# Router logits taken from the un-normed residual inside the out-projections, with the norm's factor applied per token afterwards

### What does this kernel compute?

```python
x = x + g1 * mixer(h)                                    # out-projection, residual
h2 = rmsnorm(x, norm_ffn_g) * (1.0 + sc2) + sh2          # one factor per token, a gain and a shift per channel
g_logit = h2 @ grp_w + grp_b                             # 4 groups
e_logit = (h2 @ exp_w + exp_b).reshape(n, 4, 8)          # 8 experts in each
...                                                      # best group, its best two experts, sort by expert
yb = (silu(x_blk @ w_gate[e]) * (x_blk @ w_up[e])) @ w_down[e]
```

### What does the change do?

The gain and the norm's factor commute with the product over channels except that the gain is per channel and the factor per token. So the router's weights are multiplied by the gain (one copy for tokens, one for context in layer 0), the product is taken with X itself, and each token's logits are multiplied by its factor after the turn. The shift's part, shift times weights, and the router's bias are one row of 36 numbers, added last. The weight copies and the row are made after out-projection tile 1; the logits of tiles 0 to 5 are taken after tiles 4, 5 and 6, those of tiles 6 and 7 behind the last. H is now made in two halves within VectorE's routing chain, and every transpose of H stands after the product of the expert rows. The router's weights, and layer 0's first modulation piece and an expert weight, are loaded earlier.

```diff
@@ def sp_fourier
-        for j in range(8, 10):
-            job(j)
+        job(8)
+        e.wait_ge(*ps.filled("f_y", 0, 3))
+        router_load(e, 0)
+        job(9)
@@ def pe_fourier (pe_attention alike with layer 1)
+            if m == 1:
+                pe_router_shift(e, 0)
+            if m >= 4 and m < 7:
+                pe_logits(e, 0, m - 4)
@@ def dve_fourier (dve_attention alike)
+            if m == 2:
+                dve_router_weights(e, 0)
@@ def sp_moe
         fixed(0, 1, 2)
+        if l == 0:
+            e.wait_ge(*ps.filled("f_y", 512, 3))
+        mod_load(0)
+        fixed(0, 0)
         e.wait_ge(*act_stage.of(("f", "at")[l]))
...
-        mod_load(0)
-        fixed(0, 0)
         for u in (1, 2, 3):
             mod_load(u)
...
+    def pe_router_shift(e, l):
...
+        for r in range(len(chunks(M.T))):
+            for kt in range(8):
+                m = e.matmul(o[:, 36 * r:36 * r + 36], mod(l, 3, kt, r).broadcast_to([128, 128]), M.wr[:, 64 * kt:64 * kt + 36],
+                             kt == 0, kt == 7)
+        m.then_inc(*ps.fill("r_c", l))
+
+    def dve_router_weights(e, l):
...
+        dve_gains(e, ("hm", l), l, 3, "nffn")
+        e.wait_ge(*ps.filled("r_c", l))
+        for r, (a, n) in enumerate(chunks(M.T)):
+            t, w = a // 128, n // 128
+            i = e.tt(M.cb.rearrange("p (t n) -> p t n", n=36)[:, t:t + w], ps.ap("r_c", l)[:, None, 36 * r:36 * r + 36].broadcast_to(
+                [128, w, 36]), M.rb[:, None, :].broadcast_to([128, w, 36]), ADD)
...
+            i = e.tt(by_kt(M.ws[a]), by_kt(M.wr), AM[:, r:16:2][:, :, None].broadcast_to([128, 8, 64]), MUL)
+        i.then_inc(*dve_step.up("router_weights", l))
+
+    def pe_logits(e, l, j):
...
+            for kt in (2 * j, 2 * j + 1):
+                e.wait_ge(*(ps.emptied("f_o", kt, a) if l == 0 else ps.emptied("at_o", kt)))
+                h = 64 * (kt % 2)
+                m = e.matmul(o[h:h + 64, 0:n], M.ws[a][:, 64 * kt:64 * kt + 64], X(kt, a, n), j == 0, j == 3)
...
@@ def pe_router
         if l == 0:
-            pe_mod_pieces(e, 1)
-        for i in range(3):
-            rows(i)
-
+            pe_mod_pieces(e, 0)
         e.wait_ge(*dve_step.of(l, "aa"))
...
-        rows(3)
+        if l == 0:
+            pe_mod_pieces(e, 1)
         o = ps.take("r_p", l)
...
-        for i in range(4, NT):
+        for i in range(NT):
             rows(i)
@@ def act_router
+        for a, n in chunks(M.T):
+            e.wait_ge(*ps.filled("r_l", l, a))
+            e.copy(M.lt[:, a:a + n], ps.ap("r_l", l, a)[:, 0:n]).then_inc(*ps.empty("r_l", l, a))
+        act_norm(e, (st_f, st_at)[l])
...
+        shift(0, 1, 2, 3)
         if l == 0:
             mod_row(e, M.mod, 0)
...
             mod_row(e, M.mod, 1)
+        shift(4, 5, 6, 7)
@@ def dve_router
+        def scale(*kts):
+            for kt in kts:
+                for r, (a, n) in enumerate(chunks(M.T)):
+                    e.wait_ge(*root_there(st, a))
+                    e.stt(H(kt, a, n), X(kt, a, n), AM[:, 2 * kt + r:2 * kt + r + 1], root(st, a, n), MUL, MUL).then_inc(
+                        *root_taken(st, a, kt == 7, h_scaled, ("hm", l), kt, a))
+        dve_norm(e, st)
+        e.wait_ge(*inverse.of(st.name))
         e.wait_ge(*ps.filled("r_t", l))
-        e.copy(M.LG, ps.ap("r_t", l)[:, 0:36 * NT]).then_inc(*ps.empty("r_t", l))
+        e.tt(L3, ps.ap("r_t", l)[:, 0:36 * NT].rearrange("p (t n) -> p t n", n=36), bc(small[:, 0:NT, None], 36), MUL).then_inc(
+            *ps.empty("r_t", l))
         e.wait_ge(*ps.emptied("r_t", l))
+        go(e.tt(M.LG, M.LG, M.cb[:, 0:36 * NT], ADD))
...
         go(e.tt(w2, M.m2, M.m1, SUB), l, "w2")
+        scale(0, 1, 2, 3)
...
         go(e.ts(rows[:, 128:160], p32(k("iota"))[:, 0:32], p32(k("p")), ALU.is_ge, ov, MUL), l, "by_expert")
+        scale(4, 5, 6, 7)
@@ def pe_moe
-        pe_norm(e, (st_f, st_at)[l])
-        pe_turn_over(e, ("m", l), (4, 1)[l])
+        pe_logits(e, l, 3)
+        pe_norm_sum(e, (st_f, st_at)[l])
+        pe_router_turn(e, l)
+        pe_norm_root(e, (st_f, st_at)[l])
+        pe_turn_over(e, ("m", l), 2)
         pe_router(e, l)
```

More of the change, by code:

```diff
@@ L1041, in __init__ @@
             sm = lambda n: s(NT * n).rearrange("p (t n) -> p t n", n=n)
-            self.rb, self.LG = s(1), s(NT * 36)
+            self.LG = s(NT * 36)
             self.L3 = self.LG.rearrange("p (t n) -> p t n", n=36)
@@ L1057, in __init__ @@
             self.oe = self.ex[:, 128:160]
-            assert s.at <= SLOT
+            assert s.at <= SLOT - 600
+            self.rb, self.cb = scr[:, SLOT - 552:SLOT - 516], scr[:, SLOT - 516:SLOT - 300]
             s.at = SLOT
             self.w1, self.w2, self.hst = sm(1), sm(1), s(2048)
-            self.lt = self.hst[:, 0:self.T]
+            self.wr, self.lt = slot(2, 3584, 512), slot(2, 2560, self.T)
+            self.ws = {0: slot(2, 2048, 512), 512: self.wr} if l == 0 else {0: self.wr}
             self.rt, self.rw, self.rn = s(48).bitcast(U32), s(48).bitcast(U32), s(48).bitcast(U32)
@@ L1070, in __init__ @@
             u = Scratch(at)
-            self.oa, self.wr = [u(NT * 128) for _ in range(2)], u(512)
+            self.oa = [u(NT * 128) for _ in range(2)]
             self.ob = scr[:, 0:2 * NT * 47]
@@ L1149, in sp_moe @@
         e.wait_ge(*ps.filled((st_f, st_at)[l].name, "sum"))
-        e.dma(M.wr.rearrange("p (k n) -> p k n", k=8), I["router_w"][l]).then_inc(*router_in.up(l, "w", by=16))
-        e.dma(M.rb, I["router_b"][l]).then_inc(*router_in.up(l, "b", by=16))
-        mod_load(0)
-        fixed(0, 0)
         for u in (1, 2, 3):
@@ L1191, in pe_mod_pieces, with router_load @@
             wr.done(("mod_piece", u, half), "mod", 1, u, by=None if half else pe_step)
-    def pe_router(e, l):
+    def router_load(e, l):
+        M = moes[l]
+        e.dma(M.wr.rearrange("p (k n) -> p k n", k=8), I["router_w"][l]).then_inc(*router_in.up(l, "w", by=16))
+        e.dma(M.rb, I["router_b"][l]).then_inc(*router_in.up(l, "b", by=16))
+    def pe_router_shift(e, l):
+        M = moes[l]
+        o = ps.take("r_c", l)
+        e.wait_ge(*ps.ready("r_c", l))
+        e.wait_ge(*router_in.of(l, "b"))
+        e.wait_ge(*dve_step.of("mod_b", ("rest", "last")[l]))
+        for r in range(len(chunks(M.T))):
[3 more added lines that the diff above has]
+        m.then_inc(*ps.fill("r_c", l))
@@ new lines, in dve_router_weights @@
+    def dve_router_weights(e, l):
+        M = moes[l]
+        dve_gains(e, ("hm", l), l, 3, "nffn")
[4 more added lines that the diff above has]
+                [128, w, 36]), M.rb[:, None, :].broadcast_to([128, w, 36]), ADD)
+        i.then_inc(*ps.empty("r_c", l))
+        e.wait_ge(*dve_step.of(("hm", l), "am"))
+        by_kt = lambda x: x.rearrange("p (k n) -> p k n", n=64)
+        for r, (a, n) in enumerate(chunks(M.T)):
+            i = e.tt(by_kt(M.ws[a]), by_kt(M.wr), AM[:, r:16:2][:, :, None].broadcast_to([128, 8, 64]), MUL)
+        i.then_inc(*dve_step.up("router_weights", l))
@@ new lines, in pe_logits @@
+    def pe_logits(e, l, j):
+        M = moes[l]
+        for a, n in chunks(M.T):
+            if j == 0:
+                ps.take("r_l", l, a, hold=True)
+                e.wait_ge(*ps.ready("r_l", l, a))
+                e.wait_ge(*dve_step.of("router_weights", l))
+            o = ps.ap("r_l", l, a)
+            for kt in (2 * j, 2 * j + 1):
+                e.wait_ge(*(ps.emptied("f_o", kt, a) if l == 0 else ps.emptied("at_o", kt)))
+                h = 64 * (kt % 2)
+                m = e.matmul(o[h:h + 64, 0:n], M.ws[a][:, 64 * kt:64 * kt + 64], X(kt, a, n), j == 0, j == 3)
+            if j == 3:
+                m.then_inc(*ps.fill("r_l", l, a))
+                ps.release("r_l", l, a)
@@ L1194, in pe_router, with pe_router_turn @@
+    def pe_router_turn(e, l):
         M = moes[l]
         NT, T = M.NT, M.T
[L1196 to L1207, removed]
@@ L1215, in pe_router @@
         m.then_inc(*ps.fill("r_t", l))
+    def pe_router(e, l):
+        M = moes[l]
+        NT, T = M.NT, M.T
         def rows(i):
+            e.wait_ge(*h_ready.of(("hm", l), 7))
             for q in range(2):
@@ L1267, in act_router, with shift @@
         NT = M.NT
+        for a, n in chunks(M.T):
+            e.wait_ge(*ps.filled("r_l", l, a))
+            e.copy(M.lt[:, a:a + n], ps.ap("r_l", l, a)[:, 0:n]).then_inc(*ps.empty("r_l", l, a))
+        act_norm(e, (st_f, st_at)[l])
+        def shift(*kts):
+            for kt in kts:
+                for r, (a, n) in enumerate(chunks(M.T)):
+                    e.wait_ge(*root_took((st_f, st_at)[l], a, kt == 7, h_scaled, ("hm", l), kt, a))
+                    i = e.activation(H(kt, a, n), H(kt, a, n), ACT.Identity, bias=mod(l, 3, kt, r))
+                i.then_inc(*h_ready.up(("hm", l), kt))
+        shift(0, 1, 2, 3)
         if l == 0:
             mod_row(e, M.mod, 0)
[L1270 to L1275, removed]
             mod_row(e, M.mod, 1)
+        shift(4, 5, 6, 7)
```

(23 more changed lines are left out.)

### What did one profiled run look like?

One profiled execution on the slowest core, in us unless ns is written; L12 is line 12 of the kernel. 1 busy time (PEld: TensorE's weight loads), 2 busy tenths in 40 slices (PEclk: granted clock), 3 DMA queues, 4 the chain that ended last, 5 costly groups with the idle time before them and its releaser, 6 DMA issues.

```text
span 3061.5 us, 37460 instructions
## 1 busy us (share of the span) xinstructions
PE 2858.5 (93%) x16026; PEld 1996.1 (65%) x16026; DVE 1057.8 (35%) x2100; ACT 754.4 (25%) x1311; POOL 486.1 (16%) x499
## 2 busy tenths in 40 slices
PE   7989899989969999979999998999999889999997
PEld 5778756455438766765555445888865656788886
DVE  5983310100044344321000006243265554432334
ACT  4142211111132154311111114222211164331323
POOL 0000133322200044123332320000033051000000
PEclk9999899999989999989999998999999899999998
DMA  8513999999942232379999984232411201332321
GB/s 291 191 45 131 369 378 408 414 410 408 397 178 69 71 124 83 124 280 393 414 414 416 417 346 153 83 110 83 151 35 43 100 2 56 96 110 83 110 78 54
DMA packets 140364, 621.56 MB, mean 203 GB/s; under 512 B 13967, under 2 KB 94991, under 8 KB 106528
## 3 DMA queue, kind: packets, MB, share of 16 engines
q0 software_dynamic: 40160, 403.75, 32.5%
q1 hardware_dynamic: 98880, 210.35, 19.9%
q10 hardware_dynamic: 1152, 4.98, 0.4%
HBM read 612.73 MB, written 29.36 MB: 210 GB/s over the span
## 4 chain that ended last, share of the span: by engine, by line
PE 74%; DMA 14%; DVE 6%; ACT 2%; issue 2%; POOL 1%; SPq 0%; DVEq 0%; PEldq 0%; POOLq 0%; PEld 0%; ACTq 0%
PE ps L91 71%; DMA ring<-in_exp_up,wix 9%; PE ps L94 3%; DMA hT<-in_exp_up,wix 2%; DVE scr L113 2%; ACT hT L97 1%; DMA ring<-in_w_in_ab 1%; DVE xT L113 1%; DMA ring<-in_exp_down,wix 1%; DVE scr L105 1%; DVE scr L116 0%; SPq L131 0%; DVE hT L113 0%; DMA hT<-yrows 0%; POOL yrows L138 0%
## 5 line engine op out<-in xcount | busy, mean ns | idle before, releaser
L91 PE MATMUL ps<-ring_r 128*128 128x512 f32 (+1 forms) x2688 | 768.6, 372 | 6.7 <-DVE hT_r L105 4.6
L91 PEld LDWEIGHTS ps<-ring_r 128*128 128x128 f32 x2688 | 489.7, 188 | 114.2 <-issue 19.3
L91 PE MATMUL ps<-hT_r,ring_r 128*128 128x512 f32 (+1 forms) x1256 | 467.9, 373 | 0.0
L91 PE MATMUL ps<-ring,scr 128*64 128x512 f32 (+4 forms) x1984 | 441.9, 537 | 19.6 <-DMA ring<-in_exp_up,wix 10.2
L105 DVE TENSOR_TENSOR scr<-scr,ps 64x512 f32<-64x512 f32 (+1 forms) x76 | 52.4, 690 | 751.9 <-ACT scr L97 434.7
L91 PE MATMUL ps<-scr_r,ring_r 128*128 128x512 f32 x1312 | 306.7, 390 | 0.3 <-issue 0.3
L91 PEld LDWEIGHTS ps<-ring,scr 128*64 128x64 f32 (+2 forms) x1984 | 163.1, 143 | 212.3 <-issue 199.0
L91 PEld LDWEIGHTS ps<-scr_r,ring_r 128*128 128x128 f32 x1312 | 246.3, 188 | 52.3 <-issue 0.5
L91 PEld LDWEIGHTS ps<-hT_r,ring_r 128*128 128x128 f32 x1256 | 236.7, 188 | 40.9 <-issue 0.5
L105 DVE TENSOR_TENSOR ring_r<-ring,ring_r 128x2048 fp32r<-128x2048 f32 (+1 forms) x102 | 225.3, 2231 | 99.1 <-ACT ring_r L101 98.8
L101 ACT ACTIVATE ring_r<-ring 128x2048 fp32r<-128x2048 f32 (+1 forms) x102 | 186.4, 1835 | 208.1 <-DMA ring<-in_ffn_w 142.4
(11 more groups left out here) (163 smaller groups left out, 3091.1 us busy)
## 6 DMA issues: line engine op xcount, KB each, us to landing
ring<-in_ffn_w SPq DMA_DIRECT2D x66, 1024.0 KB, 5.5
ring<-in_mod_w SPq DMA_DIRECT2D x12, 2048.0 KB, 8.5
ring<-in_mod_w SPq DMA_DIRECT2D x24, 1024.0 KB, 5.5
ring<-in_exp_up SPq DMA_DIRECT2D x4, 2048.0 KB, 8.0
ring<-in_exp_down SPq DMA_DIRECT2D x4, 2048.0 KB, 9.7
ring<-in_exp_gate SPq DMA_DIRECT2D x4, 2048.0 KB, 12.7
ring<-in_w_in SPq DMA_DIRECT2D x4, 2048.0 KB, 8.2
ring<-in_w_cd SPq DMA_DIRECT2D x6, 1024.0 KB, 5.7
```

Of the source, the lines that this page charges most:

```text
L91: return self.real.matmul(o, l, r, start=start, stop=stop) if self.real else Quiet()
```

### What were the times without the change?

| what | value |
|---|---|
| median of 3 runs | 3075.58 us |
| profiled execution, its span | 3063.27 us, 3061.5 us |
| TensorE busy, mean granted clock | 93% of the span, 0.965 |
| VectorE, ScalarE busy | 35%, 25% |
| layer 0: last out-projection matmul ends, first expert matmul starts | 288.15, 344.41 us |
| layer 0: sums of squares over channels on TensorE | 288.26 to 292.4 us |
| layer 0: counts read by VectorE, copy of the expert rows' product | 317.26, 322.10 us |
| layer 1: last out-projection matmul ends, first expert matmul starts | about 1287.1, 1331.17 us |
| layer 1: counts read, copy of the expert rows' product | 1308.84, 1313.36 us |

### What was expected?

Gapless TensorE in the out-projection, then a serial chain from norm through VectorE routing to the gather, were taken as bounds. Layer 0 losing 4.5 us and layer 1 gaining 1 made 3.5 slower, 3079 us; range 3068 to 3090.

### Faster or slower?

Run time stayed within half a per cent, up by 0.25%.

Over 20 runs of each kernel the changed one takes 3081.09 us (median, 3074.42 to 3089.01) and the one before 3075.32 (3064.79 to 3080.73): ratio 1.0025, 95% interval 1.0016 to 1.0035, so 7.7 us slower (4.9 to 10.8). The profiled execution of after took 3083.78 us.

What follows compares the result with a forecast made beforehand.

Steps and rivals of the forecast that it cites:

- layer 1: Layer 1: last matmul to first reduce 15.9 becomes 5.6, less 4.7 added before; 8 scalings give back 4.5; gain about 1 us.
- the front of the chain and the out-projection: Layer 0: 14.7 us saved between last out-projection matmul and first routing reduce; 4.0 and 4.0 added on full TensorE before it.
- the scaling inside VectorE's chain: Layer 0: scaling of h, 16 operations in 8.62 us, stands inside VectorE's routing chain; 1.3 fills waits, 7.3 is lost.
- all 48 row transposes and 4 us of modulation work stand ahead of the row-number products; they would end 4 us behind VectorE: Layer 0, TensorE: 5.7 us of transposes and 4 us of modulation precede the row-number products, which end 4 us behind VectorE.
- The rival: Layer 0's modulation weights arrive late ahead of in-order row products, adding 8 us: 3087 us; slower by over 0.3%: chance 0.23.

### Why the total was right and its parts were not

The forecast was 3.5 us slower, no real change: 4.5 lost in layer 0, 1 gained in layer 1. Measured were 7.7 us (4.9 to 10.8), inside its range. Both layers were off, and in opposite directions: layer 0 lost more, layer 1 gained more or at least lost nothing. That the total lies as near as it does is in part luck.

**The main cause.** Layer 0's expert stage starts 12.4 us later in the trace. 8.5 of it are work put into the out-projection, which is TensorE without a gap; 3.8 are lost in the routing behind it, where 13 us were saved and 16.8 given back. The stage behind is fed by DMA that is 95 to 96% busy, and the later start finds no more weights loaded (22.7 MB for 22.9). With the change in layer 1 alone the kernel took 0.9988 of the time before (0.9975 to 1.0001), where the whole change takes 1.0025: layer 0 carries all of the loss, 7 to 11 us by difference (each give or take some 5, from the two intervals). That it lies there is shown by that run; how it splits into out-projection and routing is read from the trace, with one support: the small products of the shift, made three times, lengthened layer 0's out-projection by 13.6 us and the kernel by 23.7. For the routing's part there is no such support.

The forecast's sum for layer 0 was 14.7 saved at the front, less 8.0 for the out-projection, 7.3 for the scaling and 4 for the row-number products, so 4.5 lost. The traces have 12.95, 8.5, 7.1 and 6.0, then 3.7 for rows that land late: 12.4 lost in all. So its terms were nearly right, 2 us short on the products, and one term was missing.

**Right: the front of the chain and the out-projection.** 14.7 us saved from the out-projection's end to the first routing reduce on VectorE were forecast, 12.95 came: the turn of the logits took 2.75 us, at a granted clock of 0.50, instead of the 1.50 counted. The out-projection was to grow by 8.0 and grew by 8.5. How much of the saving is the algebra's stays open: before, an 8.00 us load of modulation weights stood in this front of the chain, and the change issues it earlier.

**Right: the scaling inside VectorE's chain.** From the first reduce to the copy of the expert rows' product 11.31 us became 18.40, which is 7.1 for 7.3 forecast. Work of 8.6 us (two blocks of 4.29), put into a chain that one engine works off nearly without waits, cost 7.1.

**Failed: "all 48 row transposes and 4 us of modulation work stand ahead of the row-number products; they would end 4 us behind VectorE".** Counted from the copy of the expert rows' product they started 6.0 us later: 48 transposes took 7.51 us and not twice 2.84 (their first 4.46 us ran at a granted clock of 0.52, the rest at 1.00), and they began only behind ScalarE's second half of the shifts. The mean granted clock of the routing stretch, from the out-projection's end to the first expert matmul, fell from 0.82 to 0.67, and TensorE, part of whose work had moved forward, was busy for 45.87 of 60.10 us instead of 47.05 of 56.20. The Trainium skill, "TensorE: Matmul & The Clock Gate", Part 1: The HAM clock gate, says that the default state is the throttled one and that activity releases it, and that idleness brings it back; these numbers agree. But the step also failed as a reason: with the modulation pieces moved behind these products, the row numbers came some 4 us earlier, the first expert matmul stayed at 59.6 us behind the out-projection (60.08 with the change), and the kernel ran at 1.0031 (1.0014 to 1.0048), no better than 1.0025.

**Missed: the rows themselves.** The forecast took the row numbers for the gather's releaser. It was the landing of the last block of rows, 3.7 us of new wait, as every transpose now starts only after the last of the shifts. With all scalings in one block and rows turned earlier the wait was gone and the first expert matmul came 56.40 us behind the out-projection instead of 60.08; the time, 1.0019 (1.0006 to 1.0031) against 1.0025, doesn't resolve so small a step.

**Missed: the gather's start isn't the end.** The sum stopped at the row numbers. In layer 0, with weights queued beside it, the gather that follows took 6.90 us before and 4.64 in another trace of the same code, 7.64 after, and 8.30, 8.72 and 11.60 in three variants of the change; in layer 1 it took 3.5. So the 0.7 us between before and after mean nothing, and only the 11.60, in the run with the modulation pieces moved, stands out. The Trainium skill, "DMA: Bandwidth & Descriptors", Queues, rings and completion order, says that an engine goes round between the queues that have work for it, packet by packet; a gather that is longer beside bulk loads agrees. With 2 MB of expert weights moved behind the gather the first expert matmul came 4.6 us sooner with 2.7 MB less loaded, and the kernel took 1.0041 (1.0027 to 1.0054). An accounting made afterwards, which no run tested, takes the delay of layer 0's first expert matmul counted from the out-projection's start, 2.6 us for each MB less loaded by then, and -3.7 where layer 1 was changed:

| kernel | delay, bytes, layer 1 | sum, us | measured, us |
|---|---|---|---|
| the change | 12.4 + 0.5 - 3.7 | 9.2 | 7.7 (4.9 to 10.8) |
| all of H scaled at once, rows turned earlier | 8.6 + 0.5 - 3.7 | 5.4 | 5.8 (1.8 to 9.5) |
| modulation pieces behind the row-number products | 11.9 - 0.3 - 3.7 | 7.9 | 9.5 (4.3 to 14.8) |
| shift products three times (5.0 more in layer 1) | 23.2 + 0.6 - 3.7 + 5.0 | 25.1 | 31.4 (22.8 to 40.3) |
| weight behind the gather | 7.7 + 7.5 - 3.7 | 11.5 | 12.6 (8.3 to 16.6) |
| kernel before, weight behind the gather | 0.0 + 4.4 | 4.4 | 3.1 (0.3 to 5.8) |

The intervals are wide, each delay is from one trace, where the same code differed by 2.0 us, and -3.7 would be -1.6 by the medians. So it is a way to read these traces and no proof.

**Mis-sized: layer 1.** Forecast was a gain of 1; the change there alone gave 3.7 us (-0.3 to 7.7). The stretch that was argued from isn't shorter (88.77 us alone, 87.86 before). In the trace of the whole change its out-projection grew by 5.6 us for 4.7 forecast, its front shrank to 6.1 for 5.6, and behind the first reduce 6.0 were given back for 4.5, for here too rows release the gather. Whether there is a gain, and from where, stays open.

**The rival** was modulation weights that arrive late and cost 8 us more. One load of them does stand in the chain for 7.05 us, but ahead of the shifts, and so of the rows; it cost about 1.4 us there, by the run that moved the pieces. The piece ahead of the row-number products found its weights there. The total came 6 us under the rival's 3087.

### What carries over to other kernels?

Work taken out of a waiting chain and put into a gapless stretch or into another engine's chain was paid there nearly at full length (8.5 and 7.1 us here), so sum the places that it goes to before the place that it leaves. Follow every input of the step that ends the chain, here the gathered rows as well as their numbers. Ahead of a DMA-fed stage, look at the bytes loaded by its start beside the start itself; here that fits the runs, though none tests it alone.

### What of the hardware was unexpected

A run of small products lowered the granted clock without an idle gap. With 96 records of 36 columns back to back, TensorE by the profile busy 10.00 of 10.00 us, the clock was 0.78 in the first window and 0.50 in the next, where it is again busy 8.00 of 8.00, and the products took 15.33 us instead of three times 3.65; in the 10 us after these it was 0.93. The section on the clock gate cited above, of the Trainium skill, "TensorE: Matmul & The Clock Gate", ties the fall to idleness; these rows show it without, and the measurement decides.

A gather that starts sooner need not end sooner: started 4.4 us earlier, with the modulation pieces behind the row-number products, it took 11.60 us instead of 7.64 and landed only 0.45 us earlier.
